# State update ahead of the denominators, and a tile's last group statistics behind the next tile's first product

## The diff under test

Two moves, no work added or taken away.

On VectorE the four operations that update a chunk's state are issued at the start of `stage_b`, ahead of the denominators and of the numerators' division, where they stood at its end. On TensorE the matmul of the group statistics of a tile's third block moves from the tile's end to behind the first product of the next tile; the last tile keeps it at its end.

```diff
@@ VectorE, stage_b @@
                 views = [...]
+                for p, bank in enumerate((v_bank, k_bank)):
+                    for e in range(2):
+                        part = slice(e * DK, (e + 1) * DK)
+                        last = dve.scalar_tensor_tensor(
+                            state[part, p, :], state[part, p, :], decay[part, bass.ds(g + p * GROUPS, 1)],
+                            bank[part, e * (DV + 1):(e + 1) * (DV + 1)], ALU.mult, ALU.add)
+                last.then_inc(s.state_added, 1)
                 if not first:
                     dve.wait_ge(s.h_normed, g)
                     dve.wait_ge(s.h_turned, g)
...
                 last.then_inc(s.nums_read, 1)
-                for p, bank in enumerate((v_bank, k_bank)):
-                    for e in range(2):
-                        part = slice(e * DK, (e + 1) * DK)
-                        last = dve.scalar_tensor_tensor(
-                            state[part, p, :], state[part, p, :], decay[part, bass.ds(g + p * GROUPS, 1)],
-                            bank[part, e * (DV + 1):(e + 1) * (DV + 1)], ALU.mult, ALU.add)
-                last.then_inc(s.state_added, 1)
@@ TensorE, conv_tile @@
-            def conv_tile(c, first, _):
+            def conv_tile(c, first, last_tile):
...
-                def stats(b):
-                    pe.wait_ge(s.z_squared, c * 3 + (b + 1))
+                def stats(b, tile=c):
+                    pe.wait_ge(s.z_squared, tile * 3 + (b + 1))
...
                 cg(0)
+                if not first:
+                    stats(2, c - 1)
                 stage_a(even, c * (2 * CHUNK), CHUNK)
                 cg(1)
...
                 stats(0)
                 bg(2)
                 stats(1)
-                stats(2)
+                if last_tile:
+                    stats(2)
```

## What the kernel has to compute

```
u = cg * xin
y = conv_b + conv_w[0]*u_pad[:, :-2] + conv_w[1]*u_pad[:, 1:-1] + conv_w[2]*u_pad[:, 2:]
a_out = rmsnorm((bg * y) in 8 groups) * g_conv
# mLSTM, chunk by chunk, carry (C, n, m):
num = s @ v + w_inter * (q @ C)
den = sum(s) + w_inter * (q @ n)
h = num / max(|den|, exp(-m_t))
C_new = decay * C + (wk * k)^T @ v
n_new = decay * n + sum(wk * k)
mix = concat(a_out, rmsnorm(h) * sigmoid(o)) @ w_out
```

## The kernel as it stood

| what | before |
|---|---|
| time, median of 3 runs | 2062.49 us (2058.13 to 2064.17) |
| the profiled execution's own time | 2062.03 us |
| span in the profile | 2060.1 us |
| PE busy (TensorE) | 2002.5 us (97%) |
| DVE busy (VectorE) | 910.5 us (44%) |
| ACT busy (ScalarE) | 503.3 us (24%) |
| chain that ended last, PE | 91% |
| chain that ended last, DVE | 5% |
| span of one middle tile of the loop | about 49.2 us |

### Its profile

The page is one execution under the profiler, slowest core; times in us unless marked ns, Lnnn a source line. Parts: engine busy times, 40 slices in busy tenths (PEclk is TensorE's granted clock), DMA queues, the critical chain, the costliest instruction groups (busy, mean ns, idle before and its releaser), DMA issues.

```text
span 2060.1 us, 31004 instructions
## 1 busy us (share of the span) xinstructions
PE 2002.5 (97%) x12520; PEld 1984.1 (96%) x12520; DVE 910.5 (44%) x1563; ACT 503.3 (24%) x896; POOL 91.5 (4%) x145
## 2 busy tenths in 40 slices
PE   6999999999999998999999889999999999999998
PEld 6999999999999998999999889999999999999998
DVE  6523433333333338522677737533333333333334
ACT  5302111121121124343444423221111211121122
POOL 1000000000000013200000011100000000000001
PEclk9999999999999999999999999999999999999999
DMA  6012101110111011211112230121011101110102
GB/s 208 21 42 61 61 20 41 61 61 20 41 61 61 11 42 65 75 50 33 32 31 80 68 86 21 41 62 61 20 41 61 61 20 41 61 61 20 51 1 85
DMA packets 144177, 105.09 MB, mean 51 GB/s; under 512 B 6376, under 2 KB 136248, under 8 KB 144120
## 3 DMA queue, kind: packets, MB, share of 16 engines
q1 hardware_dynamic: 143992, 104.26, 16.5%
q10 hardware_dynamic: 128, 0.03, 0.0%
HBM read 95.36 MB, written 8.92 MB: 51 GB/s over the span
## 4 chain that ended last, share of the span: by engine, by line
PE 91%; DVE 5%; ACT 1%; DMA 1%; issue 1%; SPq 1%; ACTq 0%; DVEq 0%; POOL 0%
PE bank L204 29%; PE bank L210 28%; PE bank L209 28%; PE bank L208 1%; PE bank L206 1%; DVE ffn_normed L171 1%; DVE in_lo L163 1%; DMA raw<-in_w_out 1%; DVE ffn_root_work L143 0%; PE bank L1975 0%; PE bank L637 0%; PE bank L1989 0%; PE bank L1988 0%; PE bank L861 0%; DMA vector_rows<-in_cache_conv 0%
## 5 line engine op out<-in xcount | busy, mean ns | idle before, releaser
L204 PE MATMUL bank<-in_hi,w_hi 128*128 128x352 f32 x2256 | 738.8, 327 | 16.5 <-DVE in_lo L1128 7.5
L210 PE MATMUL bank<-in_hi,w_lo 128*128 128x352 f32 x2256 | 728.8, 323 | 0.0
L209 PE MATMUL bank<-in_lo,w_hi 128*128 128x352 f32 x2256 | 727.2, 322 | 0.0
L204 PEld LDWEIGHTS bank<-in_hi,w_hi 128*128 128x128 f32 x2256 | 425.8, 189 | 21.6 <-DVE in_lo L1128 8.1
L209 PEld LDWEIGHTS bank<-in_lo,w_hi 128*128 128x128 f32 x2256 | 428.0, 190 | 1.1
L210 PEld LDWEIGHTS bank<-in_hi,w_lo 128*128 128x128 f32 x2256 | 426.2, 189 | 0.0
L394 DVE TENSOR_TENSOR ffn_hidden<-ffn_silu,bank 128x352 f32<-128x352 f32 x132 | 68.8, 521 | 669.4 <-PE bank L210 579.6
L204 PE MATMUL bank<-ffn_hidden_hi,ffn_w_hi_more 128*128 128x352 f32 x1056 | 342.2, 324 | 0.9 <-ACT ffn_hidden_hi L341 0.8
L405 DVE SCALAR_TENSOR_TENSOR x<-bank,x 128x352 f32<-128x352 f32 x528 | 267.3, 524 | 159.5 <-PE bank L210 111.2
L210 PE MATMUL bank<-ffn_hidden_hi,ffn_w_lo_more 128*128 128x352 f32 x924 | 297.9, 322 | 0.0
L209 PE MATMUL bank<-ffn_hidden_lo,ffn_w_hi_more 128*128 128x352 f32 x924 | 297.6, 322 | 0.0
(11 more groups left out here) (227 smaller groups left out, 1500.6 us busy)
## 6 DMA issues: line engine op xcount, KB each, us to landing
raw<-in_ffn_w_gate SPq DMA_DIRECT2D x44, 512.0 KB, 3.9
ffn_raw_more<-in_ffn_w_down SPq DMA_DIRECT2D x44, 512.0 KB, 5.5
raw<-in_w_in SPq DMA_DIRECT2D x24, 512.0 KB, 3.9
raw<-in_ffn_w_up SPq DMA_DIRECT2D x22, 512.0 KB, 5.0
ffn_raw_more<-in_ffn_w_up SPq DMA_DIRECT2D x22, 512.0 KB, 5.3
x_parked<-x SPq DMA_DIRECT2D x3, 1408.0 KB, 5.6
x<-x_parked SPq DMA_DIRECT2D x3, 1408.0 KB, 9.9
raw<-in_w_out SPq DMA_DIRECT2D x8, 512.0 KB, 4.0
```

The source lines that it names most:

```text
L204: pe.matmul(out, w_hi, in_hi, start=first, stop=False)
L209: pe.matmul(out, w_hi, in_lo, start=False, stop=False)
L210: return pe.matmul(out, w_lo, in_hi, start=False, stop=last)
```

## Expected

TensorE was taken to bound the kernel where the change acts. Three boundaries at about +0.4 us and +0.5 us at the end, under 2 us in all, led to 2063.8 us, between 2059.5 and 2067.5.

## On the chip

The edit hardly moved the run time (+0.18%).

| | before | after |
|---|---|---|
| median of 20 runs each | 2063.14 us | 2066.85 us |
| ratio, 95% interval | 1 | 1.0018 [1.0011, 1.0025] |
| the profiled execution's own time | 2062.03 us | 2064.35 us |
| its span | 2060.1 us | 2062.3 us |

The account below looks back on a forecast made before the run.

Parts of the forecast that it names:

- The gain has a ceiling of 4.4 us, and little of it comes back at the boundary.: TensorE's waits for squares (2.5 us) and state (1.9 us) cap the gain; the moved statistics gain 0.1 us a boundary.
- The third mean comes 3.6 us later, and the turn back waits some 0.5 us.: Tile boundary: VectorE gets the third mean near 1069.0, not 1065.37; the norm ends near 75.6, delaying the turn back.
- VectorE stays over 1 us late up to the even chunk's update.: After the turn back, VectorE runs over 1 us late through the group norm, up to the even chunk's update.
- mostly changes its name: Even chunk: state 1.4 us sooner in its stage, numerators read 1.43 us later; TensorE's wait of up to 0.8 us mostly remains.
- The last tile loses some 0.5 us by the later squares.: Last tile: the later read of the numerators delays the squares and the loop's end by some 0.5 us.
- The strongest way to the other side: TensorE gets ahead at both places, VectorE's idle time absorbs its delay; most of 4.4 us returns, ending near 2058.5 us.

## Review

### Why the prediction was right: the direction and the mechanism held, two terms were too small

The main cause of the slowdown is the moved statistics matmul. VectorE takes the third group mean, which needs it, ahead of a weight split, the output gate and the odd chunk's norm, so VectorE stood idle 4.34 to 4.40 us at each boundary of two tiles (0.42 us before) and ran late from there to the next chunk's state update. Call the loop the stretch from the first tile's first group statistics to the first product of the output projection. Moving that matmul alone cost 7.2 us in the loop (1.7 us of it by a drop of the clock behind a wait) and 0.32% of the time; with the matmul where the change puts it, but the third mean taken behind the norm and the two steps of ScalarE that use it moved along, the kernel was 0.12% faster than before. The state update ahead of the denominators gained: alone it made the loop 1.70 us shorter. The whole change sums to 3.53 us more in the loop, 3.7 us by the medians.

The prediction was 2063.8 us, a little slower and within 0.3% of before, between 2059.5 and 2067.5; 2066.85 us lies inside, near the upper end. The sum behind it was 1.7 us, which on the median of 2062.49 us gives 2064.2 us and not 2063.8; measured were 3.7 us, about twice the sum. That the time lies inside the range is owed in part to the range, which reached 5 us to the slow side. Its steps:

- *The gain has a ceiling of 4.4 us, and little of it comes back at the boundary.* Right, and still too kind. It was to gain 0.1 us at each of three boundaries; up to the next tile's first `stage_a` the boundary cost 0.06 to 0.10 us. The 0.61 us wait for the squares went, but the next product's wait for the first mean, 0.72 to 0.81 us, stood right behind it.
- *The third mean comes 3.6 us later, and the turn back waits some 0.5 us.* Right, the second by some luck: counted from its tile's first statistics the mean came 3.9 us later, and counted from the next `stage_a` the turn back came 0.55 us later (of it 0.40 us shown as TensorE's idle time). A norm that ended at 1071.89 before ends near 1075.5 when it moves by 3.6 us, not at 1075.6 as forecast, and by that the turn back at 1075.23 would have waited 0.3 us.
- *VectorE stays over 1 us late up to the even chunk's update.* Right in kind; it was 1.8 us late there in the third tile (1083.99 before and 1087.32 after, less the 1.52 us by which the second tile's first statistics already came later). Its idle time ahead of reading the turn back (2.60 us) left 1.25 us of the delay; the other 0.56 us stand in no step of the forecast. Without that idle time the first operation of the group norm ran beside a copy by GpSimd, and took 1.81 us in place of 1.25.
- *There the wait "mostly changes its name".* This is the term that was mis-sized: taken as nothing, it measured 0.3 to 0.5 us a tile. The state alone still came 0.46 to 0.54 us too late in two tiles, though it had been put first, and 0.41 us for the numerators came on top in all three. Between the two, TensorE has only about 1 us of work, the transposes of keys and values and two short products. With VectorE on time both waits are zero, as the run with the state move alone shows. An estimate from these rows: without the 0.56 us of the step before, the 2.2 us of these waits would be up to 1.5 us shorter (0.56 us in two tiles, 0.41 us in the third). No run takes this part by itself.
- *The last tile loses some 0.5 us by the later squares.* Right: 0.38 us, with the state move alone as with the whole change; the squares are waited for 1.0 us there in place of 0.6 us.

Put together: 3 × 0.4 + 0.5 us was forecast, and 0.94 + 1.08 + 1.13 + 0.38 us measured. The difference is some 0.2 us a boundary for a gain that was a loss, and 0.3 to 0.5 us a tile for the state and the numerators. The strongest way to the other side, that VectorE's delay is absorbed in its idle time, didn't come about: the 2.6 us for which VectorE had waited for the turn back was less than the 3.9 us of the delay, so TensorE waited for VectorE from there on.

The two parts nearly add up. The state move alone made the loop 1.70 us shorter, the moved statistics alone 5.53 us longer when the drop of the clock is taken out; that is 3.83 us together, and 3.53 us were measured. So the state move gained about as much with VectorE late (2.0 us) as with VectorE on time, but it can't make up for the lateness: of the 1.9 us of waits for the state, 1.0 us stood again, with 1.2 us for the numerators beside them. The state move alone would have been the better change, with the shortest loop of all five kernels (159.42 us); by the medians, 2059.84 us, it is level with the run that takes the third mean later (2059.99 us).

### What to carry to other kernels

An engine that runs in program order pays for a result that comes later with all that stands behind its use, not only with the use: before a producer is moved back, look at what the consumer has queued behind the wait, and compare the delay (here 3.9 us) with the idle time that the consumer shows further on (here 2.6 us). Where the delay is the larger, move the consumer too, as the run did that took the third mean behind the norm. Look also at what the late engine will then run beside: here VectorE came onto a copy by GpSimd, and lost 0.56 us more. And when two results of one engine gate another within a microsecond, putting the one first that is needed first gained whether the engine was on time (1.7 us) or late (2.0 us); the waits went altogether only where it was on time for both.

### What the runs showed of the hardware that I had not expected

One operation of VectorE took longer beside a copy by GpSimd. The first operation of the group norm, a product of 128x1056 numbers with both inputs from `mix_rows`, took 1.25 us in all nine cases in which GpSimd's copy of 128x768 numbers (0.82 us) was over before it (the kernel before, the state move alone, the later mean), and 1.81 to 1.82 us in all six in which the copy had begun 0.12 to 0.13 us before it (the kernel after, the moved statistics alone). The copy itself took 0.82 to 0.83 us in both. That the copy is the cause is read from this coincidence; no run moves the copy by itself.

TensorE's clock made up part of the differences between profiled executions. Behind the same 7.51 us wait the granted clock in the first 4 us was 0.50 before the change and 0.64 after, so the same product ran for longer at 1.2 GHz, the lower of the two levels, in one than in the other, 1.4 us in the end. In the five profiled kernels that product and the turn back behind it took from 5.22 to 6.66 us, all behind the same wait of 7.51 us. And in the run with the moved statistics alone the clock was 0.62 behind one wait of 1.93 us, and 1.00 behind waits of 1.86 and 1.44 us in the same loop; the drop cost 1.67 us. The Trainium skill, TensorE: Matmul & The Clock Gate, Part 1: The HAM clock gate, says that "the default state is throttled, and activity releases the throttle", and that the point at which the clock is back varies from run to run with one kernel. The traces fit this, with 0.50 and 0.64 behind equal waits, but they are of two kernels; no two traces here are of one. For a difference of a few microseconds the length of the stretch that the change touches was the better measure: it came within 0.2 us of what was expected ahead of each of the three experiments, once the one drop of the clock was taken out.
